# Feed-forward down projections with 14 of 22 contraction chunks done as seven block products in place of eight

## The chip, the cores and the metric

One core of one Trainium2 chip runs the whole program. The metric is the device time of one execution in microseconds, as the median of three runs. The kernel before takes 1678.13 us (1677.65 to 1678.68).

The engines are named as the profile names them: PE is TensorE's matmul (PEld its weight load), DVE is VectorE, ACT is ScalarE, POOL is GpSimd, SP is SyncE, which here only issues transfers.

## The reference

Two transformer-like blocks over 256 tokens of width 1024, all in float32. The change touches one function, the gated feed-forward, which is called four times (twice in each of two layers); its inner width is 2816, which is 22 chunks of 128.

```python
def swiglu(x, w_gu, w_down):
    g, u = jnp.split(x @ w_gu, 2, axis=-1)
    return (jax.nn.silu(g) * u) @ w_down

for i in range(DEPTH):        # DEPTH = 2
    h = h + 0.5 * swiglu(rmsnorm(h, ffn1_norm[i]), ffn1_w_gu[i], ffn1_w_down[i])
    ...                       # layer 0: state-space mixer, layer 1: neighbourhood attention
    h = h + 0.5 * swiglu(rmsnorm(h, ffn2_norm[i]), ffn2_w_gu[i], ffn2_w_down[i])
    ...                       # gated per-layer embedding
```

Behind them stands a second block (three attentions, a gated mix and an MLP), which the change leaves alone.

## The kernel before

**Precision.** Every large product is made of three. Each operand is split into a rounded part (`hi`) and the rest (`lo`), and PE accumulates hi·hi, hi·lo and lo·hi in one PSUM bank. A weight tile lands in one of four raw slots (`raw`, NRAW = 4); ACT copies it rounded into one of three slots (`whi`, NSPL = 3), DVE subtracts to get `wlo` (both of its operands, `raw` and `whi`, lie in SBUF), and PE uses both. A slot of `whi`/`wlo` is free when PE has released the tile three before it; a raw slot when both split parts of the tile four before it are done.

**The feed-forward.** The up projection runs in 11 steps `c`. In each, PE does two weight tiles of 24 matmuls (4 chunks x 2 token halves x 3), each 128x128 stationary by 512 columns. ACT applies the SiLU, DVE multiplies (`fa`), PE transposes the product (`turn_a`), and ACT and DVE split it into `aThi` and `aTlo`, 22 chunks of 128 x 256 tokens. The down projection (`down`) multiplies these by `w_down`: for each half `c` of the 1024 output columns five tiles of 4 chunks and one of 2, so 132 matmuls a half and 264 in all, into banks 6 and 7, then 2 and 3. Behind each half DVE adds 0.5 times the banks to the residual `h`, and PE turns `h` (`turn`) for the next stage, in the middle of the second half for the first columns.

**What sets the order.** Each engine has its own program, written out in order by the functions `sync`, `tensor`, `scalar`, `vector` and `gpsimd`, which wait for each other by semaphores. `take(label)` in ACT's and DVE's programs splits all tiles up to two behind the one named. POOL does only small things: row statistics, a few gate and table operations in the mixers.

Of the kernel before, what the change touches and what calls it, by code (L numbers as in the profile page):

```python
# [18 lines left out]
TILE = 2048  # L19

# [23 lines left out]
def constants():  # L44
# [30 lines left out]
    "a_weigh": "exps", "v_outputs": "yev yg yTlo", "a_outputs": "yThi ysq",  # L75
# [69 lines left out]
class Plan:  # L145


    def __init__(self):
        self.tiles, self.index = [], {}

    def add(self, label, pieces, a, b):
        self.index[label] = len(self.tiles)
        self.tiles.append((pieces, a, b))


def plan_of(dr):
    p = Plan()

    def ffn(i, up, down, extra=None):
# [5 lines left out]
        for c in range(2):  # L165
# [58 lines left out]
PREP = (8, 16, 24)  # L224
HALVES = 2 * len(PREP) + 2
# [129 lines left out]
def programs(dr, mem, banks, plan, ev):  # L355
# [11 lines left out]
    pool_tiles = set()  # L367

    def wview(name, n):
        _, a, b = plan.tiles[n]  # L370
        slots = NRAW if name == "raw" else NSPL
        return mem[name][:, n % slots, 0:a * b].rearrange("p (a b) -> p a b", a=a)

    def wflat(name, n, slots):
        _, a, b = plan.tiles[n]
        return mem[name][:, n % slots, 0:a * b]
# [117 lines left out]
    def sync(S):  # L494
# [3 lines left out]
        def load(n):  # L498
            pieces, a, b = plan.tiles[n]
            slot = wflat("raw", n, NRAW).rearrange("p (a b) -> p a b", a=a)  # L500
            if n >= NRAW:
                last = (n - NRAW,) if n - NRAW > 1 else (n - NRAW, 3)
                S.wait_ge(*at("w_hi", *last))
                S.wait_ge(*at("w_lo" if n - NRAW not in pool_tiles else "w_lo_p", *last))
            c = 0
            for src in pieces:
                wd = src.shape[2]
                e.dma_start(slot[:, :, c:c + wd], src).then_inc(*sig(f"d_w{n % NRAW}", n, by=16))
# [51 lines left out]
    def tensor(T):  # L560
# [13 lines left out]
        def take(*label):  # L574
# [5 lines left out]
            T.wait_ge(*at("w_lo_p" if n in pool_tiles else "w_lo", n))  # L580
# [115 lines left out]
        def closing_block(labels, bs, xhi, xlo, first, between=None):  # L696
# [6 lines left out]
            for t in range(2):  # L703
                for i, (label, hi, lo, kk) in enumerate(held):
                    nk = hi.shape[1]
                    for k in range(nk):
# [4 lines left out]
                        if between and t and i == 0 and k == 1:  # L711
                            between()
# [2100 lines left out]
```

## Time and profile before

| what | value |
|---|---|
| median of three runs | 1678.13 us |
| span of the profiled execution (first to last instruction) | 1676.1 us |
| PE busy | 1664.8 us, 99% |
| PEld / DVE / ACT / POOL busy | 85% / 64% / 54% / 5% |
| mean granted TensorE clock | 0.998 of full speed |
| mean DMA rate | 179 GB/s |

The busy share of an engine is an average over stages. The mean time of one matmul in the profile runs from its issue to its modelled end, and consecutive matmuls overlap, so the pace of PE is read from a stretch of many, not from that mean. The profiled execution's own time is its span of 1676.1 us; the median of the timed runs is 2.0 us above it.

### The profile page before, as it was taken

The numbers are of one execution on the slowest core, as the hardware profiler recorded it, in microseconds if no ns is written. First come the engines' busy times: TensorE is split into PE (matmuls) and PEld (weight loads), VectorE is DVE, ScalarE is ACT, GpSimd is POOL, SyncE is SP. The second block draws the span as 40 slices with busy tenths as digits, with TensorE's granted clock in tenths as the row PEclk, the third lists the DMA queues.
The fourth block names the chain that finished last, engine by engine and source line by source line (L and its number), as shares of the span: only waits on it lengthen the run. The fifth ranks groups of instructions, "written<-read, shape, count | busy, mean of one in ns | idle before, by whom it ended". The sixth has DMA issues, their size and how long they took to land.

```text
span 1676.1 us, 23021 instructions
## 1 busy us (share of the span) xinstructions
PE 1664.8 (99%) x9366; PEld 1426.7 (85%) x9366; DVE 1068.0 (64%) x1364; ACT 898.6 (54%) x1279; POOL 86.1 (5%) x79
## 2 busy tenths in 40 slices
PE   8999999999999999999999999999999999999998
PEld 6888899999788888888888778888889999988886
DVE  5554678999965545755457766555655577766643
ACT  5443566777864444744346665444553556564532
POOL 0000000000100000000007500000000000000000
PEclk9999999999999999999999999999999999999999
DMA  9655567666466554686555336655565533465551
GB/s 306 192 178 184 158 191 208 179 196 209 156 200 198 187 188 165 188 242 209 181 175 195 119 101 214 185 180 188 180 197 153 174 103 126 152 211 178 176 192 60
DMA packets 243978, 300.58 MB, mean 179 GB/s; under 512 B 9248, under 2 KB 175520, under 8 KB 243872
## 3 DMA queue, kind: packets, MB, share of 16 engines
q1 hardware_dynamic: 238224, 289.25, 54.5%
q10 hardware_dynamic: 5648, 9.85, 2.2%
q8 instruction: 75, 1.23, 0.3%
q14 instruction: 31, 0.25, 0.0%
HBM read 297.96 MB, written 1.11 MB: 178 GB/s over the span
## 4 chain that ended last, share of the span: by engine, by line
PE 99%; DVE 1%; DMA 0%; ACT 0%; ACTq 0%; DVEq 0%; issue 0%
PE bank L564 95%; PE bank L567 4%; DMA h<-in_x 0%; DVE wlo L1967 0%; DVE hTlo L1970 0%; DVE xn L1970 0%; DVE h L1970 0%; ACT hThi L1412 0%; DVE xn L2019 0%; DVEq L2740 0%; ACT xn L1409 0%; ACTq L1924 0%; ACTq L1923 0%; ACT L1920 0%; ACTq L2740 0%
## 5 line engine op out<-in xcount | busy, mean ns | idle before, releaser
L1967 DVE TENSOR_TENSOR wlo<-raw,whi 128x2048 fp32r<-128x2048 f32 (+2 forms) x284 | 622.4, 2195 | 326.5 <-ACT whi L1412 326.5
L1412 ACT ACTIVATE whi<-raw 128x2048 fp32r<-128x2048 f32 (+2 forms) x284 | 518.2, 1832 | 244.8 <-PE bank L564 240.9
L564 PE MATMUL bank<-whi,hThi 128*128 128x512 f32 x1056 | 420.7, 398 | 0.0
L564 PE MATMUL bank<-wlo,hThi 128*128 128x512 f32 x1056 | 412.3, 390 | 0.3 <-DVE wlo L1967 0.3
L564 PE MATMUL bank<-whi,hTlo 128*128 128x512 f32 x1056 | 396.8, 391 | 0.0
L564 PE MATMUL bank<-hThi,whi 128*128 128x256 f32 x888 | 253.3, 285 | 0.0
L564 PE MATMUL bank<-hThi,wlo 128*128 128x256 f32 x888 | 251.2, 283 | 0.0
L564 PE MATMUL bank<-hTlo,whi 128*128 128x256 f32 x888 | 251.2, 283 | 0.0
L564 PEld LDWEIGHTS bank<-whi,hThi 128*128 128x128 f32 x1056 | 198.6, 188 | 44.3 <-issue 6.0
L564 PEld LDWEIGHTS bank<-whi,hTlo 128*128 128x128 f32 x1056 | 198.5, 188 | 42.6 <-DVE hTlo L1970 0.3
L564 PEld LDWEIGHTS bank<-wlo,hThi 128*128 128x128 f32 x1056 | 198.8, 188 | 40.5 <-DVE wlo L1967 1.8
L564 PEld LDWEIGHTS bank<-hThi,whi 128*128 128x128 f32 x888 | 169.5, 191 | 3.6 <-issue 3.1
L564 PEld LDWEIGHTS bank<-hThi,wlo 128*128 128x128 f32 x888 | 169.5, 191 | 0.2
L564 PEld LDWEIGHTS bank<-hTlo,whi 128*128 128x128 f32 x888 | 169.5, 191 | 0.2
L564 PE MATMUL bank<-whi,aThi 128*128 128x512 f32 x352 | 137.8, 391 | 0.0
L564 PE MATMUL bank<-whi,aTlo 128*128 128x512 f32 x352 | 137.1, 389 | 0.0
L564 PE MATMUL bank<-wlo,aThi 128*128 128x512 f32 x352 | 137.0, 389 | 0.0
L1412 ACT ACTIVATE aThi<-bank 128x512 fp32r<-128x512 f32 x44 | 26.3, 598 | 155.1 <-PE bank L567 155.1
L1409 ACT ACTIVATE ftmp<-bank,st 128x256 f32<-128x256 f32 x88 | 41.5, 475 | 105.6 <-PE bank L564 105.5
L2564 POOL TENSOR_TENSOR st<-st,cst 128x1 f32<-128x1 f32 (+2 forms) x35 | 36.5, 1057 | 1147.4 <-DVE st L1992 1075.2
L1967 DVE TENSOR_TENSOR aTlo<-bank,aThi 128x512 fp32r<-128x512 f32 x44 | 30.4, 691 | 80.8 <-ACT aThi L1412 80.8
L564 PEld LDWEIGHTS bank<-whi,aTlo 128*128 128x128 f32 x352 | 66.1, 188 | 13.8
(222 smaller groups left out, 1883.4 us busy)
## 6 DMA issues: line engine op xcount, KB each, us to landing
raw<-in_ffn_w_gu SPq DMA_DIRECT2D x172, 512.0 KB, 4.9
raw<-in_ffn_w_down SPq DMA_DIRECT2D x40, 1024.0 KB, 5.0
raw<-in_w_in SPq DMA_DIRECT2D x30, 1024.0 KB, 5.2
raw<-in_ssd_w_in SPq DMA_DIRECT2D x16, 1024.0 KB, 5.6
raw<-in_ssd_w_in SPq DMA_DIRECT2D x32, 512.0 KB, 5.5
raw<-in_w_up SPq DMA_DIRECT2D x16, 1024.0 KB, 5.4
raw<-in_w_down SPq DMA_DIRECT2D x16, 1024.0 KB, 5.0
raw<-in_na_w_qkv SPq DMA_DIRECT2D x12, 1024.0 KB, 5.2
```

The lines of the kernel that those rows point to most:

```text
L564: return T.e.matmul(out, lhsT, rhs, start=start, stop=stop, skip_group_check=skip)
L567: return T.e.transpose(out, in_, ident)
L1409: return e.activation(out, in_, func, **kw)
L1412: return e.activation(out, in_, ACT.Identity, **kw)
L1967: return e.tensor_tensor(out, a, b, op)
L2564: return e.tensor_tensor(out, a, b, op)
```

## The change

Two chunks of the contraction, two token halves and two halves of the output columns make a 2 x 2 by 2 x 2 block product: eight block products, each of three matmuls. The changed kernel does it with seven, after Strassen and Winograd, for 7 pairs of chunks (PAIRS = 7, chunks 0 to 13) in each of the four feed-forwards. Chunks 14 to 21 are done as before (`rest`).

- The activation side needs four sums of blocks a pair. POOL makes them from an SBUF copy of the transposed product (`differences`: `araw` to `dsum`) in the up projection's first seven steps; ACT and DVE split them (`dThi`, `dTlo`).
- The weight side needs four sums of weight blocks a pair. A pair's weights land as one 128x2048 tile (`paired`). POOL makes the four sums of 512 columns (`sums`: one operation of 1024 columns, two of 512) into one of three buffers `ts0` to `ts2`; this is a tile of its own (`mixed`), split by ACT and DVE like a landed one. Of the paired tile three of four blocks are split (1536 columns), of the mixed one all four.
- PE does 9 matmuls for the paired tile and 12 for the mixed one. The seven products are accumulated over the pairs in banks 0, 1, 2, 4, 5, 6, 7 (bank 3 is used by `rest`), and merged at the end by DVE (`merged`) and two additions on POOL.
- The order of tiles in a down projection is now: `rest` (0,0) of 4 chunks; paired and mixed 0 and 1; `rest` (1,0) of 2 chunks; paired and mixed 2 to 6; `rest` (0,1), (1,1), (1,2) of 4, 4 and 2 chunks. The second half's turns of `h` move behind matmuls of the last two tiles.
- SP's load of the attention's table and of the second embedding's rows moves from the third feed-forward to a place between the tiles of the attention's projection.

DVE in the first feed-forward's down projection, before: the splits of the twelve tiles (`wlo`), and the additions to `h`.

```order
L1967 TENSOR_TENSOR aTlo<-bank,aThi 128x512 [waits s_aThi]
L1967 TENSOR_TENSOR wlo<-raw,whi 128x2048 [waits s_w_hi] x2
L1967 TENSOR_TENSOR wlo<-raw,whi 128x1024 [waits s_w_hi]
L1967 TENSOR_TENSOR wlo<-raw,whi 128x2048 [waits s_w_hi] x2
L1970 SCALAR_TENSOR_TENSOR h<-bank,h 128x512 [waits s_half]
```

The same place on DVE in the changed kernel; `ts` is a buffer that POOL has filled with sums.

```order
L2103 TENSOR_TENSOR wlo<-ts_74,whi 128x2048 [waits s_w_hi]
L2103 TENSOR_TENSOR aTlo<-bank,aThi 128x512 [waits s_aThi]
L2103 TENSOR_TENSOR wlo<-raw,whi 128x1536 [waits s_w_hi]
L2103 TENSOR_TENSOR wlo<-ts_75,whi 128x2048 [waits s_w_hi]
L2103 TENSOR_TENSOR wlo<-raw,whi 128x1024 [waits s_w_hi]
L2103 TENSOR_TENSOR wlo<-raw,whi 128x1536 [waits s_w_hi]
L2103 TENSOR_TENSOR wlo<-ts_76,whi 128x2048 [waits s_w_hi]
```

From there the pair of 1536 and 2048 columns repeats to the seventh pair. The splits of a down projection go from twelve tiles to nineteen.

POOL in and around the first feed-forward, before: nothing between the row statistics and the mixer's gates.

```order
L2564 TENSOR_TENSOR st<-st,cst 128x1 [waits s_d_c,s_ms]
L2564 TENSOR_TENSOR st<-st,cst 128x1 [waits s_ms] x3
L2564 TENSOR_TENSOR gate<-gate 128x512 [waits s_v_weigh,s_a_outputs]
```

POOL there in the changed kernel, from the last activation sums into the weight sums.

```order
L2742 TENSOR_TENSOR dsum<-araw 128x256 [waits s_dTlo,s_araw]
L2742 TENSOR_TENSOR dsum<-araw,dsum 128x128 [waits s_g_differences] x2
L2742 TENSOR_TENSOR ts_74<-raw 128x1024 [waits s_dTlo,s_d_w3]
L2742 TENSOR_TENSOR ts_74<-ts_74,raw 128x512 [waits s_g_sums] x2
L2742 TENSOR_TENSOR ts_75<-raw 128x1024 [waits s_w_rel,s_d_w0]
L2742 TENSOR_TENSOR ts_75<-ts_75,raw 128x512 [waits s_g_sums] x2
L2742 TENSOR_TENSOR ts_76<-raw 128x1024 [waits s_d_w2]
L2742 TENSOR_TENSOR ts_76<-ts_76,raw 128x512 [waits s_g_sums] x2
```

The first pair's sums wait for the last activation sum to be split (buffer `ts0` overlays it), the second pair's for PE's last matmul of the up projection (`ts1` and `ts2` overlay the normalized input), and from the fourth pair on each waits for the split of the mixed tile three before it.

```diff
-            for y in range(6):
-                nk = min(4, 22 - 4 * y)
-                p.add(("down", i, c, y), [wsrc(down, 4 * y, nk, c * 512, 512)], nk, 512)
+        def rest(c, y):
+            k0, nk = REST[c, y]
+            p.add(("down", i, c, y), [wsrc(down, k0, nk, c * 512, 512)], nk, 512)
+        rest(0, 0)
+        for j in range(PAIRS):
+            p.add(("paired", i, j), [wsrc(down, 2 * j, 2, 512, 512), wsrc(down, 2 * j, 2, 0, 512)], 2, 1024)
+            p.add(("mixed", i, j), None, 4, 512)
+            if j == 1:
+                rest(1, 0)
+        rest(0, 1)
+        rest(1, 1)
+        rest(1, 2)
...
+REST = {(0, 0): (14, 4), (0, 1): (18, 4), (1, 0): (14, 2), (1, 1): (16, 4), (1, 2): (20, 2)}
...
+            q, slot = plan.raw_of[n], wview("raw", n)
+            if q >= NRAW:
+                m = plan.raws[q - NRAW]
+                last = (m,) if m > 1 else (m, 3)
                 S.wait_ge(*at("w_hi", *last))
-                S.wait_ge(*at("w_lo" if n - NRAW not in pool_tiles else "w_lo_p", *last))
+                S.wait_ge(*at("w_lo", *last))
+                if labels[m][0] == "paired":
+                    S.wait_ge(*at("tsum", *labels[m][1:]))
...
-            down(("down", i), aThi, aTlo, 6, r + 1, lambda: turn_a(10))
+            mixed_down(i, r + 1, lambda: turn_a(10))
+        def mixed_down(i, r, turn_last):
+            aThi, aTlo, dThi = mem["aThi"], mem["aTlo"], mem["dThi"]
+            tok = (slice(0, P), slice(P, 256))
+            def block_of(k, t):
+                return aThi[:, k, tok[t]], aTlo[:, k, tok[t]]
+            def difference(j, x):
+                return dThi[:, j, x, :], dTlo(j)[:, x, :]
+            def three_products(b, stationary, hi, lo, start, stop):
+                xh, xl = stationary
+                mm(banks[b], xh, hi, start, False)
+                mm(banks[b], xh, lo, False, False)
+                return mm(banks[b], xl, hi, False, stop)
+            def rest(c, y, bs, starts):
+                k0, nk = REST[c, y]
+                label = ("down", i, c, y)
+                hi, lo = take(*label)
+                T.wait_ge(*at("aTlo", i, (k0 + nk - 1) // 2))
+                for k in range(nk):
+                    for t in range(2):
+                        last = three_products(bs[t], block_of(k0 + k, t), hi[:, k, :], lo[:, k, :], starts[t] and k == 0, False)
+                last.then_inc(*sig(*named(label)))
+            def seven(j):
+                first, final = j == 0, j == PAIRS - 1
+                hi, lo = take("paired", i, j)
+                T.wait_ge(*at("aTlo", i, j))
+                T.wait_ge(*at("dTlo", i, j))
+                three_products(0, block_of(2 * j, 0), hi[:, 0, 512:1024], lo[:, 0, 512:1024], first, final)
+                three_products(2, difference(j, 2), hi[:, 1, 0:512], lo[:, 1, 0:512], first, False)
+                three_products(6, block_of(2 * j + 1, 0), hi[:, 1, 512:1024], lo[:, 1, 512:1024], False, False).then_inc(
+                    *sig("w_rel", "paired", i, j))
+                hi, lo = take("mixed", i, j)
+                if first:
+                    clear(4)
+                three_products(4, difference(j, 0), hi[:, 0, :], lo[:, 0, :], first, final)
+                three_products(5, block_of(2 * j, 1), hi[:, 1, :], lo[:, 1, :], first, final)
+                three_products(1, difference(j, 1), hi[:, 2, :], lo[:, 2, :], first, final)
+                three_products(7, block_of(2 * j + 1, 1), hi[:, 3, :], lo[:, 3, :], False, False).then_inc(*sig("w_rel", "mixed", i, j))
+            clear(6, 7)
+            rest(0, 0, (6, 7), (True, True))
+            turn_last()
+            clear(0, 1, 2, 3, 5)
+            for j in range(PAIRS):
+                seven(j)
+                if j == 1:
+                    rest(1, 0, (2, 3), (False, True))
+            for b, event in ((0, "um"), (1, "um"), (4, "h12p"), (5, "wm")):
+                empties[b] = (event, i)
+            closing_block([("down", i, 0, 1)], (6, 7), aThi, aTlo, REST[0, 1][0])
+            residual_in(r, 0, (6, 7))
+            held, k0 = [], REST[1, 1][0]
+            for y in (1, 2):
+                hi, lo = take("down", i, 1, y)
+                held += [(hi[:, k, :], lo[:, k, :], y) for k in range(REST[1, y][1])]
+            T.wait_ge(*at("aTlo", i, 10))
+            for t in range(2):
+                for k, (hi, lo, y) in enumerate(held):
+                    last = three_products(2 + t, block_of(k0 + k, t), hi, lo, False, k == len(held) - 1)
+                    if t == 0 and k == 2:
+                        turn(r, 0, 0)
+                    if t == 0 and k == 3:
+                        turn(r, 1, 0)
+                    if t and r == 1 and k == 1:
+                        turn(1, 0, 1)
+                    if t and k == REST[1, 1][1] - 1:
+                        last.then_inc(*sig(*named(("down", i, 1, 1))))
+                last.then_inc(*sig(*half(("down", i, 1, 2), t)))
+            residual_in(r, 1, (2, 3))
...
-                copy(flat(aThi[:, 2 * c:2 * c + 2, :]), banks[4 + c % 2]).then_inc(*sig("aThi", i, c))
+                b = banks[4 + c % 2]
+                if c >= PAIRS:
+                    copy(flat(aThi[:, 2 * c:2 * c + 2, :]), b).then_inc(*sig("aThi", i, c))
+                    return
+                if c >= 2:
+                    A.wait_ge(*at("dsum", i, c - 2))
+                copy(mem["araw"][:, c % 2, :], b).then_inc(*sig("araw", i, c))
+                copy(aThi[:, 2 * c, 0:P], b[:, 0:P])
+                copy(aThi[:, 2 * c + 1, :], b[:, 256:512]).then_inc(*sig("aThi", i, c))
+            def high_d(c):
+                A.wait_ge(*at("dsum", i, c))
+                d = mem["dsum"][:, c % 2, :]
+                copy(aThi[:, 2 * c, P:256], d[:, 0:P])
+                copy(flat(mem["dThi"][:, c, :, :]), d[:, P:512]).then_inc(*sig("dThi", i, c))
+            def mixed_down(r):
+                take("down", i, 0, 0)
+                high_a(10)
+                for j in range(PAIRS):
+                    take("paired", i, j)
+                    take("mixed", i, j)
+                    if j == 1:
+                        take("down", i, 1, 0)
+                A.wait_ge(*at("w_rel", "paired", i, PAIRS - 1))
+                copy(flat(mem["ftmp"][:, :, :]), banks[0], scale=0.5).then_inc(*sig("root", i))
+                take("down", i, 0, 1)
+                take("down", i, 1, 1)
...
+            def low_d(c):
+                V.wait_ge(*at("dThi", i, c))
+                d = mem["dsum"][:, c % 2, :]
+                tt(aTlo[:, 2 * c, P:256], d[:, 0:P], f(aThi[:, 2 * c, P:256]), ALU.subtract)
+                tt(flat(dTlo(c)), d[:, P:512], f(flat(mem["dThi"][:, c, :, :])), ALU.subtract).then_inc(*sig("dTlo", i, c))
+            def merged():
+                um, wm = flat(mem["ftmp"][:, :, :]), flat(fa[:, :, :])
+                V.wait_ge(*at("root", i))
+                stt(h[:, 0, chunk(0)], banks[0], 0.5, h[:, 0, chunk(0)], ALU.mult, ALU.add).then_inc(*sig("h11", i))
+                V.wait_ge(*at("w_rel", "mixed", i, PAIRS - 1))
+                stt(um, banks[1], 0.5, um, ALU.mult, ALU.subtract).then_inc(*sig("um", i))
+                stt(h[:, 0, chunk(1)], banks[4], 0.5, h[:, 0, chunk(1)], ALU.mult, ALU.add).then_inc(*sig("h12p", i))
+                V.wait_ge(*at("um", i))
+                stt(wm, banks[5], 0.5, um, ALU.mult, ALU.add).then_inc(*sig("wm", i))
+                stt(h[:, 1, chunk(1)], banks[4], 0.5, h[:, 1, chunk(1)], ALU.mult, ALU.add).then_inc(*sig("h22p", i))
+                V.wait_ge(*at("wm", i))
+                tt(h[:, 1, chunk(0)], h[:, 1, chunk(0)], wm, ALU.subtract).then_inc(*sig("h21", i))
...
+            def mixed_down(r):
+                take("down", i, 0, 0)
+                low_a(10)
+                for j in range(PAIRS):
+                    take("paired", i, j)
+                    take("mixed", i, j)
+                    if j == 1:
+                        take("down", i, 1, 0)
+                merged()
+                take("down", i, 0, 1)
+                V.wait_ge(*at("h21", i))
+                for t in range(2):
+                    residual(r, t, 0, half(("down", i, 0, 1), t), 6 + t, 0.5)
+                take("down", i, 1, 1)
+                early_quarters(r)
+                V.wait_ge(*at("h22", i))
+                for t in range(2):
+                    residual(r, t, 1, half(("down", i, 1, 2), t), 2 + t, 0.5)
+                    if r == 1 and t == 0:
+                        low(1, 0, 1)
+                        mean_square(1, 0)
+                if r == 1:
+                    scaled(0)
+                take("down", i, 1, 2)
...
+        def differences(i, c):
+            a, d = mem["araw"][:, c % 2, :], mem["dsum"][:, c % 2, :]
+            pairs = lambda x: x.rearrange("p (x c) -> p x c", x=2)
+            outer = bass.AP(a.tensor, a.offset, [list(list(a.ap)[0]), [384, 2], [1, P]])
+            G.wait_ge(*at("araw", i, c))
+            if c >= 2:
+                G.wait_ge(*at("dTlo", i, c - 2))
+            tt(pairs(d[:, 0:256]), a[:, P:256].unsqueeze(1).to_broadcast([P, 2, P]), outer, ALU.subtract).then_inc(*sig("dpair", i, c))
+            G.wait_ge(*at("dpair", i, c))
+            tt(d[:, 256:384], a[:, 384:512], d[:, 0:P], ALU.subtract).then_inc(*sig("droot", i, c))
+            G.wait_ge(*at("droot", i, c))
+            tt(d[:, 384:512], a[:, 256:384], d[:, 256:384], ALU.subtract).then_inc(*sig("dsum", i, c))
+        def sums(i, j):
+            n = tile["paired", i, j]
+            w, o = mem["raw"][:, plan.raw_of[n] % NRAW, :], mem[f"ts{j % 3}"][:, :]
+            halves = lambda x: x.rearrange("p (x c) -> p x c", x=2)
+            G.wait_ge(*landed(n))
+            if j >= 3:
+                G.wait_ge(*at("w_lo", tile["mixed", i, j - 3]))
+            elif j:
+                G.wait_ge(*at("w_rel", "up", i, 10, 1))
+            else:
+                G.wait_ge(*at("dTlo", i, PAIRS - 1))
+            tt(halves(o[:, 0:1024]), halves(w[:, 512:1536]), w[:, 0:512].unsqueeze(1).to_broadcast([P, 2, 512]), ALU.add).then_inc(*sig("tfirst", i, j))
+            G.wait_ge(*at("tfirst", i, j))
+            tt(o[:, 1024:1536], o[:, 0:512], w[:, 1024:1536], ALU.add).then_inc(*sig("tsecond", i, j))
+            G.wait_ge(*at("tsecond", i, j))
+            tt(o[:, 1536:2048], o[:, 1024:1536], w[:, 1536:2048], ALU.add).then_inc(*sig("tsum", i, j))
+        def ffn(i, extra=None):
+            for c in range(PAIRS):
+                differences(i, c)
+                if c == 2 and extra is not None:
+                    ple_rstd(extra)
+            for j in range(PAIRS):
+                sums(i, j)
+            G.wait_ge(*at("h12p", i))
+            tt(h[:, 0, chunk(1)], h[:, 0, chunk(1)], flat(mem["ftmp"][:, :, :]), ALU.add).then_inc(*sig("h12", i))
+            G.wait_ge(*at("wm", i))
+            G.wait_ge(*at("h22p", i))
+            tt(h[:, 1, chunk(1)], h[:, 1, chunk(1)], flat(mem["fa"][:, :, :]), ALU.add).then_inc(*sig("h22", i))
...
+    put("araw", [P, 2, 512], F32, z + 64 * 1024)
+    put("dsum", [P, 2, 512], F32, z + 68 * 1024)
+    put("ts0", [P, TILE], F32, z + 64 * 1024)
+    put("ts1", [P, TILE], F32, hT0)
+    put("ts2", [P, TILE], F32, hT0 + 8 * 1024)
+    put("dThi", [P, PAIRS, 3, P], F32R, a0)
+    put("dTloA", [P, 5, 3, P], F32R, z + 56 * 1024)
+    put("dTloB", [P, PAIRS - 5, 3, P], F32R, z + 72 * 1024)
```

## Rows read from the trace of the kernel before

**Rows 1.** The page: busy time; and the chain that ended last.

```profile
PE 1664.8 (99%) x9366; PEld 1426.7 (85%) x9366; DVE 1068.0 (64%) x1364; ACT 898.6 (54%) x1279; POOL 86.1 (5%) x79
PE 99%; DVE 1%; DMA 0%; ACT 0%; ACTq 0%; DVEq 0%; issue 0%
```

**Rows 2.** The chain, first feed-forward's down projection: start us, us, what.

```profile
131.61 10.93 PE bank L564 x48
142.54 0.44 PE bank L567 x4
142.98 29.96 PE bank L564 x132
172.94 0.88 PE bank L567 x8
```

**Rows 3.** Windows, that stage: us, then busy us of each engine, clock, DMA, GB/s.

```profile
137.10:198.80 61.70, 61.70 (x282) 51.13 (x282) 27.77 (x29) 25.24 (x32) 0.23 (x1) 1.00 0.57 175
```

**Rows 4.** Groups by form (page 5's columns): a matmul of the stage; splits of weights.

```profile
L564 PE MATMUL bank<-whi,aThi 128*128 128x512 f32 x352 | 137.8, 391 | 0.0
L1967 DVE TENSOR_TENSOR wlo<-raw,whi 128x2048 fp32r<-128x2048 f32 x262 | 601.7, 2299 | 303.9 <-ACT whi L1412 303.9
L1967 DVE TENSOR_TENSOR wlo<-raw,whi 128x1024 fp32r<-128x1024 f32 x12 | 14.7, 1223 | 18.8 <-ACT whi L1412 18.8
L1412 ACT ACTIVATE whi<-raw 128x2048 fp32r<-128x2048 f32 x262 | 500.1, 1913 | 208.4 <-PE bank L564 204.5 <-DMA cum<-ct 3.2 <-DMA raw<-in_ffn_w_gu 0.7
```

**Rows 5.** Timeline, POOL alone, a gate operation of 512 columns, twice.

```profile
453.31 1.30 POOL L2564 TENSOR_TENSOR gate<-gate 128x512 f32<-128x512 f32 x1 [9.14 <-DVE EW L1967]
458.58 3.21 POOL L2564 TENSOR_TENSOR gate<-gate 128x512 f32<-128x512 f32 x1 [3.97 <-ACT gate L1409]
```

**Rows 6.** Timeline of DVE under the second of them.

```profile
458.35 2.28 DVE L1967 TENSOR_TENSOR wlo<-raw,whi 128x2048 fp32r<-128x2048 f32 x1
460.56 0.86 DVE L1970 SCALAR_TENSOR_TENSOR xTs<-xTs,prm,bank 128x256 f32<-128x256 f32 x2
```

**Rows 7.** Timeline of POOL and DVE, a POOL operation of 1024 columns.

```profile
1375.95 3.14 POOL L2564 TENSOR_TENSOR oS<-oT,oS 128x1024 fp32r<-128x1024 f32 x1 [156.57 <-ACT oS L1412]
...
1374.56 2.29 DVE L1967 TENSOR_TENSOR wlo<-raw,whi 128x2048 fp32r<-128x2048 f32 x1 [1.06 <-ACT whi L1412]
1376.77 0.68 DVE L1967 TENSOR_TENSOR gts<-bank,hwb 128x512 f32<-128x512 f32 x1
```

**Rows 8.** Timeline of POOL, table operations of 256 columns, back to back.

```profile
895.95 7.29 POOL L2564 TENSOR_TENSOR bm<-tb,cst 128x256 f32<-128x256 f32 x8
906.39 14.15 POOL L2564 TENSOR_TENSOR bm<-tb,cst 128x256 f32<-128x256 f32 x12
```

**Rows 9.** Timeline of DVE under these two.

```profile
896.68 2.75 DVE L1967 TENSOR_TENSOR wlo<-raw,whi 128x2048 fp32r<-128x2048 f32 x1
...
907.15 5.46 DVE L1967 TENSOR_TENSOR wlo<-raw,whi 128x2048 fp32r<-128x2048 f32 x2
...
915.04 2.85 DVE L1967 TENSOR_TENSOR wlo<-raw,whi 128x2048 fp32r<-128x2048 f32 x1
```

**Rows 10.** Groups by form: DVE's additions to the residual.

```profile
L1970 DVE SCALAR_TENSOR_TENSOR h<-bank,h 128x512 f32<-128x512 f32 x20 | 13.3, 685 | 23.1 <-PE bank L564 23.1
```

**Rows 11.** Timeline of PE at the start of the program.

```profile
5.11 0.63 PE L567 MATMUL bank<-cst,h 128*128 128x128 f32 x4 [0.26 <-DMA h<-in_x]
8.24 1.11 PE L567 MATMUL bank<-cst,h 128*128 128x128 f32 x4 [2.50 <-DMA h<-in_x]
```

**Rows 12.** Windows there (granted clock behind POOL's busy time).

```profile
6.00:9.00 3.00, 0.76 (x4) 0.73 (x5) 0.61 (x3) 1.66 (x5) 0.00 (x0) 0.84 1.03 353
9.00:12.00 3.00, 3.00 (x9) 1.89 (x8) 2.55 (x8) 2.61 (x7) 0.00 (x0) 0.59 1.07 369
12.00:15.00 3.00, 3.00 (x18) 2.29 (x17) 1.50 (x3) 1.06 (x5) 0.00 (x0) 1.00 1.05 379
```

**Rows 13.** DMA issues: KB each, median us from issue to landing.

```profile
raw<-in_ffn_w_down SPq DMA_DIRECT2D x40, 1024.0 KB, 5.0
```

More of the change, by code:

```diff
@@ L366, in programs, with columns_of_tile, wsplit, wsource @@
     nabank, thbank = na_banks(), three_banks()
-    pool_tiles = set()
     def wview(name, n):
         _, a, b = plan.tiles[n]
-        slots = NRAW if name == "raw" else NSPL
-        return mem[name][:, n % slots, 0:a * b].rearrange("p (a b) -> p a b", a=a)
-    def wflat(name, n, slots):
+        slot = plan.raw_of[n] % NRAW if name == "raw" else n % NSPL
+        return mem[name][:, slot, 0:a * b].rearrange("p (a b) -> p a b", a=a)
+    labels = list(plan.index)
+    def columns_of_tile(n):
         _, a, b = plan.tiles[n]
-        return mem[name][:, n % slots, 0:a * b]
+        return slice(512 if labels[n][0] == "paired" else 0, a * b)
+    def wsplit(name, n):
+        return mem[name][:, n % NSPL, columns_of_tile(n)]
+    def wsource(n):
+        if labels[n][0] == "mixed":
+            return mem[f"ts{labels[n][2] % 3}"][:, :]
+        return mem["raw"][:, plan.raw_of[n] % NRAW, columns_of_tile(n)]
+    def landed(n):
+        if labels[n][0] == "mixed":
+            return at("tsum", *labels[n][1:])
+        return at(f"d_w{plan.raw_of[n] % NRAW}", n)
+    def dTlo(c):
+        return mem["dTloA"][:, c, :, :] if c < 5 else mem["dTloB"][:, c - 5, :, :]
     def rstd(r, t):
@@ L542, in sync @@
         e.dma_start(cst[:, 130:NCST], dr["cst"][:, 130:NCST]).then_inc(*sig("d_c2", by=16))
-        for n in range(2, len(plan.tiles)):
+        for n in plan.raws[2:]:
             if n == tile["yout", 7] + 5:
                 pos(0)
-            if n == tile["up", 2, 0, 0] + 8:
+            if n == tile["qkv", NA_CHUNKS[1], 0]:
                 table()
-            if n == tile["down", 2, 0, 0]:
                 pos(1)
@@ L1975, in ahead @@
                 V.ready += 1
-                if n in pool_tiles:
-                    continue
                 V.wait_ge(*at("w_hi", n))
-                tt(wflat("wlo", n, NSPL), wflat("raw", n, NRAW), f(wflat("whi", n, NSPL)), ALU.subtract).then_inc(*sig("w_lo", n))
+                tt(wsplit("wlo", n), wsource(n), f(wsplit("whi", n)), ALU.subtract).then_inc(*sig("w_lo", n))
         split4 = lambda x: x.rearrange("p (a b) -> p a b", a=4)
@@ new lines, in mixed_down @@
+            def mixed_down(r):
[12 more added lines that the diff above has]
+                take("down", i, 1, 1)
+                early_quarters(r)
+                V.wait_ge(*at("h22", i))
[4 more added lines that the diff above has]
+                        mean_square(1, 0)
+                if r == 1:
+                    scaled(0)
+                take("down", i, 1, 2)
+                if r == 1:
+                    mean_square(1, 1)
+                    low(1, 1, 1)
+                    scaled(1)
+                else:
+                    late_quarters(r)
@@ L2564, in tt @@
             return e.tensor_tensor(out, a, b, op)
-        def ahead(m):
-            while G.ready < min(m, len(plan.tiles)):
-                n = G.ready
-                G.ready += 1
-                if n in pool_tiles:
-                    G.wait_ge(*at("w_hi", n))
-                    tt(wflat("wlo", n, NSPL), wflat("raw", n, NRAW), f(wflat("whi", n, NSPL)), ALU.subtract).then_inc(*sig("w_lo_p", n))
-        def take(*label):
-            ahead(tile[label] + NSPL)
         def rstds(r):
@@ L2637, in three @@
             for what, n in three_steps():
-                if what == "gate" and n % 2 == 0:
-                    take("gate", n // 2)
-                elif what == "keep" and n in (3, 7):
+                if what == "keep" and n in (3, 7):
                     br = n // 4
```

106 lines of the change are left out of this document (47 added, 59 removed).

## The prediction

> **What bounds the kernel now.** I read the page first. PE is busy 99% of the span, and the chain that ended last is PE for 99% of it [rows 1], so the kernel is as long as its matmuls, and what shortens PE's list shortens the kernel as long as PE isn't made to wait. Second, the pace of PE. The mean matmul of 512 columns is shown with 391 ns [rows 4], but these overlap; the chain in the first down projection has 132 of them in 29.96 us and 48 in 10.93 us [rows 2], which is 0.227 us each. A sum made with 391 ns would promise 33 us; it is the wrong figure. Third, the stage itself: in the 61.7 us of the first down projection DVE is busy 27.8, ACT 25.2 and POOL 0.2 us, at a granted clock of 1.00 [rows 3]. The four down projections have the same program. Fourth, how POOL and DVE behave when both work, as POOL gets real work here for the first time.
>
> **The matmuls.** A pair of chunks goes from 24 matmuls to 21. 3 x 7 pairs x 4 feed-forwards = 84 matmuls x 0.227 us = 19.1 us less. All lie on the chain. The transposes stay in number.
>
> **The splits.** A pair had two thousand columns of weights to split; now 1536 of the landed tile and 2048 of the sums. A split of 2048 holds DVE for 2.21 us (from 458.35 to the next start at 460.56 [rows 6]); one of 1024 about 1.15 (1223 ns [rows 4], less the 0.07 by which starts overlap ends). 1536 columns aren't in the trace: between 1.15 and 2.21, I take the middle, 1.67. So DVE has 3.9 us a pair, and ACT, at 1.91 us for 2048 columns [rows 4], somewhat less. PE now takes 21 x 0.227 = 4.77 us a pair. DVE alone would fit.
>
> **POOL's sums.** An operation of 512 columns takes 1.30 us undisturbed [rows 5]. One of 1024 columns took 3.14 us, of which 0.82 lay under DVE's running split, which ended at 1376.77 [rows 7]: 2.32 us are its own; twice the 512 would be 2.6. The changed operation repeats one input, which no row shows; I take 2.32 and keep 2.6. A pair is then 2.32 + 2 x 1.29 = 4.9 us, up to 5.2. Alone this too would nearly fit beside PE's 4.77, as the first pair is summed early.
>
> **Both together.** They don't overlap. The 512-column operation that started 0.23 us behind a DVE split took 3.21 us and ended at 461.79, that is 1.23 us after the split had let go [rows 5, 6]. Eight table operations took 7.29 us with one split among them, twelve took 14.15 us with three [rows 8, 9]. With 0.635 us each (7.29 less 2.21, by eight) twelve and three splits make 7.62 + 6.63 = 14.25 us: the sum, not the larger. The other way the splits grow from 2.28 to 2.75 and 2.85 us, by what was left of a running POOL operation [rows 9]. An operation of DVE with one input in PSUM is not held (0.68 us for `gts` under POOL's 1024 columns [rows 7]). All weight splits read `raw` or `ts` and `whi`, both in SBUF, and POOL reads SBUF. The Trainium skill says this as a rule that speaks against the change (SBUF — State Buffer, Who interferes with whom): the port pair shared by the two is an exclusive lock, taken by a DVE operation with two SBUF inputs against one of GpSimd that reads SBUF, and the second blocks until the first ends. By that rule, the trace agrees: 1.23 us after the lock came free.
>
> So a pair costs 4.9 + 3.9 = 8.8 us of this shared resource against 4.77 us of PE. I count from PE's last matmul of the up projection, where the second pair's sums may start, to PE's start on the seventh mixed tile. POOL: pairs 2 to 7, 6 x 4.9 = 29.4 us. DVE: seven mixed tiles 15.5, six paired tiles 10.0, the short tile 1.15, so 26.6 us. Behind the last sum ACT must round it before DVE can subtract, 1.9 us in which neither works. Together 57.9 us. PE alone would be there after 24 matmuls, a turn, 12 matmuls, six pairs and nine matmuls: 5.45 + 0.44 + 2.72 + 28.6 + 2.04 = 39.3 us. The wait is 18.6 us, x 4 = +74.4 us. It should come as waits of PE for `wlo`, 1 to 4 us before a mixed tile. Loads don't add to it: a 1 MB tile lands in 5.0 us [rows 13], its slot is free several pairs ahead, and the three sum buffers are reused three pairs later.
> Where the page GPSIMD Engine Reference of the Trainium skill (Elementwise — side-by-side cycle accounting) is taken in place of the rows, 4497 ns for 2048 columns, a pair's sums are an estimated 4.5 us, and the total would be about 10 us lower; no run here shows that form undisturbed.
>
> **The end of the stage.** From PE's start on the seventh mixed tile it is 2.7 us for that tile and 5.45 us for 24 matmuls, 8.2 us, until PE needs the last tile's split. DVE has by then two splits (4.4 us), six operations of the merge (3.7 us; 685 ns for such an addition [rows 10], starts closer) and this 1024-column split (1.15), together 9.3 us, and up to 1.3 us more if one of POOL's two additions holds it: 1 to 2.4 us late. I take 2, x 4 = +8 us. The next stage's turns then have 24 matmuls behind them, enough cover.
>
> **The clock.** Before, it never fell within the body. At the start PE did little and idled 2.50 us before 8.24 [rows 11], and the granted clock was 0.84, then 0.59, then 1.00 once PE was busy again [rows 12], so near its lower level (1.2 GHz) for part of that row. The waits forecast here are as long, so some matmuls will run at the lower level. While PE waits anyway that costs nothing; what counts is the last tile and the first matmuls behind it. Bounds 0 and the full stage (below); by the nearest row I take 2 us, x 4 = +8 us.
>
> **Costed at nothing.** The activation sums in the up projection: three POOL operations a step (0.7 us and less each), two more copies on ACT and two more subtractions on DVE, beside 10.93 + 0.44 us of PE [rows 2]. If a split were late by one POOL operation in every step it would be 0.7 x 28 = 20 us, but a split has two tiles, 10.9 us, of cover. The table's load is moved to among the attention's tiles; four raw slots are 22 us of PE work, and it is needed later; exposed, its 2.75 MB at 5.0 us a MB [rows 13] would be 14 us. ACT's copy and the waits for POOL's additions sit under the last two tiles.
>
> **The sum.** 1676.1 - 19.1 + 74.4 + 8 + 8 = 1747.4 us of span; the median of the runs lies 2.0 us above the span, so 1749 us.
>
> **Rivals.**
> First, not slower but faster: POOL and DVE overlap here. For it: DVE's PSUM-reading operations aren't held, and the total needs only to shrink from 57.9 to below 39.3 us, as it would if more than two thirds of POOL's time ran under DVE. POOL alone needs 29.4 + 1.9 + 2.2 = 33.5 us, PE is never late, and the time is 1676.1 - 19.1 + 4 + 2 = 1663 us. Against it: six out of six meetings in the rows add up [rows 5 to 9]. Chance 0.08.
> Second, the clock decides: the waits hold the clock low through the stage. 183 matmuls of 512 columns at 1.2 GHz are 0.427 us each, 78 us in place of 57.9 + 2.7, so +18 us a stage and about 1813 us. Against it: a slow PE is a busy one, and in the row in which PE is busy throughout the clock stands at 1.00 again [rows 12]. Chance 0.08.
> Third, the exclusion holds but the waits are a third of those forecast, since sums with a repeated input read less and are shorter, or run further ahead: 1749 - 50 = about 1699 us. Chance 0.07.
>
> **How the numbers follow.** Forecast 0.77. Its own bounds: 2.6 for 2.32 us (+7), 1536 columns at 1.5 or 1.8 us (-4, +3), the end of the stage 0 to 4 us each (±8), the clock 0 to 8 us each (-8, +24). The range 1700 to 1785 reaches to the edge of the third rival and leaves out the first and the second. Within 0.2% (3.4 us, what a measurement here can tell from no change) 0.02; faster 0.09, by the first rival; slower 0.89.
>
> **What would show it.** PE busy down to about 94%, with 60 to 80 us of waits for `wlo` in four blocks; POOL's 1024-column sums at 2.3 us alone and 4 to 4.5 when they meet a split; a distance of 8.5 to 9 us between mixed tiles; 21 matmuls in 4.77 us. I am wrong if the mixed tiles come every 5 us, or if the clock's row in these stages is far below 0.9.

## The result, and the profile after the change

The changed kernel takes 1737.66 us (median of 4 runs, 1736.54 to 1739.04), the kernel before 1677.89 us (4 runs, 1677.38 to 1678.68): a ratio of 1.0356, 95% interval 1.0341 to 1.0371. The forecast was 1749, with a range of 1700 to 1785. The profiled execution has a span of 1734.7 us, 58.6 more than before.

The page after, in the order of [rows 1]: busy time, then the engines' shares of the chain that ended last.

```profile
PE 1667.0 (96%) x9282; PEld 1415.7 (82%) x9282; DVE 1206.6 (70%) x1500; ACT 968.9 (56%) x1423; POOL 376.0 (22%) x255
PE 83%; POOL 12%; DVE 4%; ACT 1%; issue 0%; DMA 0%; ACTq 0%; DVEq 0%; POOLq 0%
```

PE has 84 matmuls less and is yet busy for 2.2 us longer, and POOL, not on the chain before, holds 12% of it. What PE waited for (us in total, times, longest):

```profile
PE bank L602 <- DVE wlo L2103: 52.8, 29, 3.4
PE bank L602 <- issue: 3.9, 8, 0.6
```

The second line belongs to the first: its waits end with a paired tile's split too (in the first stage DVE's split ends at 147.88 and PE starts at 147.98). These 56.7 us don't pay for the slowdown alone: the span grew by 58.6 and the absent matmuls should have taken 19.1 off it, so 77.7 us have to be found. The other 21 are in PE's busy time: 1667.0 against 1664.8 - 19.1 = 1645.7 is 21.3 us more for the work that is left. An estimated 9 us of this are only the edges of the 37 waits: the last matmul ahead of one counts with its whole record of 0.39 us, where the next would have started after 0.23, and behind it the second matmul starts 0.31 after the first. The rest is slow matmuls, as windows of the first down projection show (us, busy us of PE, PEld, DVE, ACT, POOL, granted clock, DMA share, GB/s; the first is the stretch of [rows 3]):

```profile
137.10:198.80 61.70, 49.90 (x200) 38.42 (x199) 48.01 (x21) 28.78 (x20) 50.40 (x18) 0.94 0.38 123
168.00:172.00 4.00, 4.00 (x11) 3.14 (x12) 2.50 (x1) 0.34 (x1) 3.92 (x3) 0.57 0.00 0
184.00:188.00 4.00, 3.30 (x9) 2.66 (x10) 3.31 (x2) 0.00 (x0) 3.92 (x2) 0.68 0.00 0
```

POOL is busy 50.4 us of the 61.7 and DVE 48.0. Both figures hold the time in which one blocks the other, so together they make 98 us of "work" in 62 us, and neither engine looks full on its own. Behind a wait the granted clock falls to 0.57 (0.50 is 1.2 GHz, 1.00 is 2.4 GHz) and PE's matmuls stretch; since PE would otherwise have waited longer for the next split, this only moves time from "waiting" to "busy".

The chain of the stage (start us, us, what), from the end of the up projection on:

```profile
131.18 5.51 PE bank L602 x24
...
136.82 2.43 POOL ts L2742
...
185.77 2.68 POOL ts L2742
188.48 1.93 ACT whi L1520
190.43 6.70 DVE wlo L2103 x3
...
203.20 2.32 PE bank L602 x9
```

In the place of 132 unbroken matmuls [rows 2], the chain is POOL's from 136.82 to 188.45, then ACT's rounding, then DVE's last four splits with the merge between them. PE waits for these splits: it starts the seventh mixed tile at 192.87 (timeline of PE) and is held up again, for the last split, until 203.20.

```profile
192.87 0.47 PE L602 MATMUL bank<-whi,dThi 128*128 128x512 f32 x1 [1.55 <-DVE wlo L2103]
```

The timeline of POOL has the sums with their lengths (start us, us, what):

```profile
136.82 2.42 POOL L2742 TENSOR_TENSOR ts<-raw 128x1024 f32<-128x1024 f32 x1 [11.09 <-PE bank L602]
...
171.59 2.40 POOL L2742 TENSOR_TENSOR ts<-raw 128x1024 f32<-128x1024 f32 x1
174.07 5.98 POOL L2742 TENSOR_TENSOR ts<-ts,raw 128x512 f32<-128x512 f32 x2
180.02 2.38 POOL L2742 TENSOR_TENSOR ts<-raw 128x1024 f32<-128x1024 f32 x1
...
199.00 1.29 POOL L2742 TENSOR_TENSOR h<-h,ftmp 128x512 f32<-128x512 f32 x1 [10.55 <-DVE h L2106]
```

and that of DVE over the same stretch:

```profile
173.61 2.53 DVE L2103 TENSOR_TENSOR wlo<-ts,whi 128x2048 fp32r<-128x2048 f32 x1 [3.12 <-ACT whi L1520]
176.07 2.84 DVE L2103 TENSOR_TENSOR wlo<-raw,whi 128x1536 fp32r<-128x1536 f32 x1
182.03 2.52 DVE L2103 TENSOR_TENSOR wlo<-ts,whi 128x2048 fp32r<-128x2048 f32 x1 [3.13 <-ACT whi L1520]
...
190.43 2.29 DVE L2103 TENSOR_TENSOR wlo<-ts,whi 128x2048 fp32r<-128x2048 f32 x1 [3.12 <-ACT whi L1520]
```

The engines take turns in a strict order. POOL's 1024 columns run alone, 2.38 us, while DVE waits 3.13 us for its next source. Two splits then enter among POOL's two 512-column sums, which take 5.98 us (from 174.07 on) in place of 2 x 1.29, the length of such an addition undisturbed (the row at 199.00). The mixed splits come 182.03 - 173.61 = 8.42 us apart, against 4.77 us in which PE uses up a pair.

Groups by form, for the whole program (busy us, mean ns | idle before):

```profile
L2103 DVE TENSOR_TENSOR wlo<-ts,whi 128x2048 fp32r<-128x2048 f32 x28 | 81.9, 2926 | 44.3 <-ACT whi L1520 44.3
L2742 POOL TENSOR_TENSOR ts<-ts,raw 128x512 f32<-128x512 f32 x56 | 154.7, 2762 | 4.4
```

A split of 2048 columns went from 2299 ns [rows 4] to 2926, and a 512-column sum takes 2762 against 1.30 us alone [rows 5]. These two means in a list of groups are what an exclusion looks like.

### The profile page after: what moved, and what is told of

It is laid out like the page before. It is cut to its first block, busy times and chain, and to the rows that moved or that the text cites. A ratio compares the mean times of both kernels' runs of the same rounds, so it can differ in the third digit from the quotient of the medians.

```text
span 1734.7 us, 23453 instructions
## 1 busy us (share of the span) xinstructions
PE 1667.0 (96%) x9282; PEld 1415.7 (82%) x9282; DVE 1206.6 (70%) x1500; ACT 968.9 (56%) x1423; POOL 376.0 (22%) x255
## 4 chain that ended last, share of the span: by engine, by line
PE 83%; POOL 12%; DVE 4%; ACT 1%; issue 0%; DMA 0%; ACTq 0%; DVEq 0%; POOLq 0%
PE bank L602 80%; POOL ts L2742 12%; PE bank L605 4%; DVE wlo L2103 2%; DVE h L2106 0%; ACT whi L1520 0%; DMA h<-in_x 0%; DVE fa L2106 0%; DVE ftmp L2106 0%; DVE rTlo L2106 0%; DVE hTlo L2106 0%; DVE xn L2106 0%; DVE h L2103 0%; ACT hThi L1520 0%; ACT rThi L1520 0%
## 5 line engine op out<-in xcount | busy, mean ns | idle before, releaser
L2103 DVE TENSOR_TENSOR wlo<-raw,whi 128x2048 fp32r<-128x2048 f32 (+2 forms) x284 | 646.8, 2283 | 213.3 <-ACT whi L1520 213.3
L1520 ACT ACTIVATE whi<-raw 128x2048 fp32r<-128x2048 f32 (+2 forms) x284 | 506.5, 1790 | 163.7 <-PE bank L602 160.0
L2742 POOL TENSOR_TENSOR ts<-ts,raw 128x512 f32<-128x512 f32 x56 | 154.7, 2762 | 4.4
L2103 DVE TENSOR_TENSOR wlo<-ts,whi 128x2048 fp32r<-128x2048 f32 x28 | 81.9, 2926 | 44.3 <-ACT whi L1520 44.3
L602 PE MATMUL bank<-whi,aThi 128*128 128x512 f32 x240 | 98.6, 411 | 8.3 <-DVE wlo L2103 4.4
L1520 ACT ACTIVATE whi<-ts 128x2048 fp32r<-128x2048 f32 x28 | 53.7, 1916 | 89.7 <-POOL ts L2742 78.9
L2742 POOL TENSOR_TENSOR ts<-raw 128x1024 f32<-128x1024 f32 x28 | 77.2, 2757 | 119.8 <-DMA raw<-in_ffn_w_down 75.4
L602 PE MATMUL bank<-whi,aTlo 128*128 128x512 f32 x240 | 95.9, 400 | 0.0
L602 PE MATMUL bank<-wlo,aThi 128*128 128x512 f32 x240 | 95.8, 399 | 0.0
```

What stands on the lines that cost most here:

```text
L602: return T.e.matmul(out, lhsT, rhs, start=start, stop=stop, skip_group_check=skip)
L1520: return e.activation(out, in_, ACT.Identity, **kw)
L2103: return e.tensor_tensor(out, a, b, op)
L2742: return e.tensor_tensor(out, a, b, op)
```

## The experiments

The theory: POOL's sums and DVE's splits exclude each other, and the shared time paces the stage. Its rivals: POOL is simply too slow, the order of the splits is what is late, or the clock takes the time. Runs 1 to 4 share one kernel before (1678.07 us, 13 runs), runs 5 to 7 another set of it (1678.39 us, 14 runs).

**Run 1: POOL as busy as now, but only writing.**

```
- tt(halves(o[:, 0:1024]), halves(w[:, 512:1536]), ...).then_inc(*sig("tfirst", i, j))
+ e.memset(o[:, 0:2048], 0.01).then_inc(*sig("tfirst", i, j))
(the same in place of the second and third sum)
```

> The changed kernel, but POOL's three weight-sum operations of a pair each write 2048 columns of a constant into the same buffer and read nothing; all waits, buffers, splits and matmuls stay. The weight sums are left out. Theory (POOL's reads and DVE's two-input splits exclude each other): no exclusion is left in the down projections, DVE's splits of the mixed tiles go back from a mean of 2.93 us to 2.3, PE isn't late for the mixed tiles, and the time is that of the fewer matmuls plus the late last split, 1676 - 19 + 4 x 1 to 2 + 2 = 1660 to 1667 us. Rival (POOL's own pace and the chain sum, ACT, DVE set the time, whatever POOL reads): if three writes take about the 5 us of the three sums, the time stays near 1738 us; the mixed tiles stay 8.4 us apart.

Measured: 1675.23 us (8 runs, 1671.78 to 1678.22), ratio 0.9983 (0.9973 to 0.9993). POOL and DVE in the first stage of this kernel (timeline):

```profile
162.66 1.82 POOL L2841 MEMSET ts<- 128x2048 f32 x1
...
163.82 2.29 DVE L2103 TENSOR_TENSOR wlo<-ts,whi 128x2048 fp32r<-128x2048 f32 x1 [0.71 <-ACT whi L1520]
166.12 1.76 DVE L2103 TENSOR_TENSOR wlo<-raw,whi 128x1536 fp32r<-128x1536 f32 x1
168.59 2.29 DVE L2103 TENSOR_TENSOR wlo<-ts,whi 128x2048 fp32r<-128x2048 f32 x1 [0.71 <-ACT whi L1520]
```

POOL now works 3 x 1.82 = 5.5 us a pair, more than the sums' own 5.0, yet DVE's splits are back at 2.29 us and come every 4.77 us, PE's own pace. 62 us are gone. So it isn't POOL's length, nor the semaphores between the engines: it is that POOL reads while DVE splits. That both inputs of the split must lie in SBUF for this isn't tested by this run; [rows 7], where an operation with one input in PSUM isn't held, speak for it. The Trainium skill has this distinction (SBUF — State Buffer, Who interferes with whom): a DVE instruction with two SBUF inputs contends with a GpSimd one that reads SBUF and not with one that only writes it. The trace agrees, with 2.29 us beside writes against 2.93 beside sums.

The time missed its expectation by about 8 us. PE's waits are for the last split of the stage, 2.4 us in each of four stages where 1 to 2 were expected, and its matmuls behind it show the rest (waits; timeline of PE; window there):

```profile
PE bank L602 <- DVE wlo L2103: 10.4, 6, 2.4
...
652.90 0.66 PE L602 MATMUL bank<-whi,aThi 128*128 128x512 f32 x1 [2.40 <-DVE wlo L2103]
...
656.34 0.44 PE L602 MATMUL bank<-whi,aTlo 128*128 128x512 f32 x1
...
652.00:655.00 3.00, 2.10 (x5) 1.73 (x6) 3.00 (x4) 0.51 (x1) 0.00 (x0) 0.67 0.36 96
```

The nine matmuls from 652.90 on take 3.7 us in place of 2.3: the granted clock fell to 0.67 behind the wait of 2.40 us. The waits of 2.40 us in the third and fourth stage were followed by a lower clock too (0.66 and 0.54 over 3 us), the wait of 2.37 us in the first by matmuls at full pace, and the runs spread over 6.4 us; which waits are followed by a lower clock stays open.

**Run 2: the sums on DVE.** They stand in the vector program, in front of the mixed tile's split one pair earlier; the first pair's stand in the last step of the up projection.

```
+ if labels[n][0] == "mixed" and labels[n][2] + 1 < PAIRS:
+     sums(labels[n][1], labels[n][2] + 1)
...
+ if c == 10:
+     sums(i, 0)
```

> The changed kernel with all weight sums on DVE, the next pair's ahead of the split of a mixed tile; POOL keeps the activation sums and two additions. Theory: DVE then has 3.75 us of splits and 1.15 + 2 x 0.61 = 2.4 us of sums a pair, 6.15 us against 8.4 now and 4.77 of PE. From the end of the up projection to the seventh mixed tile 14 + 26 + 1 to 2 = 41 to 42 us against 56.0 now and 39.3 of PE; minus 14.3 us a stage, 1738 - 57 = about 1680 us, near the kernel before. Rival (DVE, the busier engine, is the bound by itself and POOL helped): more work on DVE makes it slower than 1738 us.

Measured: 1708.25 us (4 runs), ratio 1.0179 (1.0164 to 1.0194). DVE's timeline:

```profile
165.18 2.29 DVE L2103 TENSOR_TENSOR wlo<-ts,whi 128x2048 fp32r<-128x2048 f32 x1
167.38 1.75 DVE L2103 TENSOR_TENSOR wlo<-raw,whi 128x1536 fp32r<-128x1536 f32 x1
169.05 1.22 DVE L2103 TENSOR_TENSOR ts<-raw 128x1024 f32<-128x1024 f32 x1
170.31 1.42 DVE L2103 TENSOR_TENSOR ts<-ts,raw 128x512 f32<-128x512 f32 x2
171.64 2.29 DVE L2103 TENSOR_TENSOR wlo<-ts,whi 128x2048 fp32r<-128x2048 f32 x1
```

One engine does all the work of two and the kernel is 29 us faster than with a helper: a pair costs 6.46 us in place of 8.42, since DVE adds 2048 columns in 2.6 us where POOL needs 5.0. The direction bears out the theory; the size missed by 28 us. The expectation had PE on the seventh mixed tile 41 to 42 us behind the up projection, and that tile's split was ready only at 184.18, 47 us behind: 0.3 us more a pair (6.46 against 6.15), holes in which DVE waits for ACT early in the stage (one of 1.39 us ahead of 158.61), and a low clock behind the late last split in three stages of four. What each is worth wasn't measured apart; run 4 bears on the last.

**Run 3: the last split ahead of the merge.** The sums stay on POOL.

```
  um, wm = flat(mem["ftmp"][:, :, :]), flat(fa[:, :, :])
+ ahead(tile["down", i, 0, 1] + NSPL)
  V.wait_ge(*at("root", i))
```

> The changed kernel with one step moved: DVE splits the stage's last tile (1024 columns) ahead of the merge instead of behind it. Theory: PE's wait of 2.2 us at 200.95 for this split goes in each of four stages, and at most 0.3 us of a later wait for the turned residual comes in its place: 1738 - 8 = 1730 us. Rival: the merge is what PE needs next, so the wait only moves to the turns: 1738 us.

Measured: 1730.62 us (4 runs, 1730.29 to 1731.08), ratio 1.0311 (1.0296 to 1.0327). 7 us, as expected: the late last split is real, and an eighth of the loss; the order of this split isn't what cost the rest. In the first stage half of its lateness of 2.0 us is the same exclusion again, as the timelines of POOL and DVE in the changed kernel show:

```profile
200.59 1.38 POOL L2742 TENSOR_TENSOR h<-h,fa 128x512 f32<-128x512 f32 x1 [0.31 <-issue]
...
200.76 2.29 DVE L2103 TENSOR_TENSOR wlo<-raw,whi 128x1024 fp32r<-128x1024 f32 x1
```

The split of 1024 columns takes 2.29 us where it takes 1.22 undisturbed [rows 4], as POOL's second addition of the merge reads SBUF beside it. Ahead of the merge it meets none of POOL's additions.

**Run 4: both edits of runs 2 and 3.**

> Both edits of the last two kernels. Theory: they add, 1680 - 8 = 1672 us, 6 us below the kernel before. What is left above 1676 - 19 + 2 = 1659 is DVE's 6.15 us a pair against PE's 4.77, some 2 to 3 us a stage. Rival (the merge or the clock holds the rest): 1680 us or more.

Measured: 1693.43 us (4 runs, 1690.75 to 1694.8), ratio 1.0086 (1.0069 to 1.0103). Against run 2 this is 15 us less, twice what the same edit gave in run 3. Most of it is waiting time, as PE's waits in run 2, then run 4, show:

```profile
PE bank L602 <- DVE wlo L2103: 35.2, 22, 2.4
...
PE bank L602 <- DVE wlo L2103: 25.3, 17, 1.9
```

The last split came 2.4 us late in every stage of run 2, but 1.89, 0.32, 0.30 and 1.89 us in the changed kernel, so there was more to gain. These 9.9 us and 4.0 us less of PE's busy time (1659.9 against 1655.9) make the 14.0 us between the two profiled spans. Windows just behind the last split, first and second stage, show where the 4.0 us come from: of run 2,

```profile
197.00:200.00 3.00, 3.00 (x12) 2.37 (x10) 0.78 (x2) 0.00 (x0) 0.00 (x0) 0.54 0.93 243
672.00:675.00 3.00, 3.00 (x9) 2.22 (x9) 2.44 (x2) 0.00 (x0) 0.00 (x0) 0.50 0.95 271
```

and of run 4:

```profile
197.00:200.00 3.00, 3.00 (x18) 2.47 (x17) 2.21 (x7) 2.83 (x11) 0.00 (x0) 1.00 1.16 293
668.00:671.00 3.00, 3.00 (x18) 2.48 (x17) 3.00 (x5) 2.82 (x11) 0.00 (x0) 1.00 0.51 190
```

A granted 0.54 and 0.50 became 1.00, and 12 and 9 matmuls in 3 us became 18. With the wait its low clock goes. The expectation missed by 21 us; it stood on that of run 2, which missed by 28.

**Run 5: run 1 with the last split first.**

> The kernel with POOL's weight-sum operations turned into writes of a constant (the weight sums are left out), and with the stage's last split ahead of the merge. With the writes alone the mixed tiles came every 4.77 us and PE still waited 2.2 to 2.4 us for the last split in each stage, and behind that wait nine matmuls took up to 3.88 us in place of 2.3 at a granted clock of 0.67 to 0.76. Theory: both go together, 1675 - 4 x 2.2 - 4 x 1.2 = about 1661 us, which is the span before less 19.1 us, plus 0.6 us a stage for the waits at seven more tiles. Rival: the clock's loss belongs to the denser DVE and POOL work and not to PE's wait; then only 9 us go and it is 1666 us or more.

Measured: 1661.22 us (4 runs, 1660.22 to 1662.48), ratio 0.9897 (0.9883 to 0.991), as expected; the rival (1666 us or more) is out: moving the split took away the wait and the slow matmuls behind it. The chain in the first stage of this kernel:

```profile
142.18 43.68 PE bank L602 x192
```

192 matmuls in 43.68 us are 0.2275 each, without a break. So 17.2 us is what the seven products in place of eight are worth when nothing else is in the way, against 19.1 counted; the changed kernel pays 76 us on top of this. Run 1 and this one leave out work, so it is a bound, not a version to use.

**Runs 6 and 7: five pairs in place of seven.** The two chunk pairs set free go back to ordinary tiles, spread among the pairs, so that between its first and its last pair a stage has 60 matmuls of ordinary tiles in place of 12, with time for the splits. In all PE has 6 matmuls more a stage than in the changed kernel. Run 6 has the sums on DVE, run 7 on POOL; both have the last split first and compute the whole reference.

```
- PAIRS = 7
+ PAIRS = 5
+ MID = {0: (1, 0), 1: (0, 2), 2: (1, 3)}     # ordinary tiles behind pairs 0, 1, 2
```

> Five pairs in place of seven, sums on DVE, the last split ahead of the merge, and the ordinary tiles spread: one of 2 chunks behind pair 0, of 4 behind pairs 1 and 2. 60 matmuls less, 13.7 us. Theory: a pair with its sums costs DVE 6.46 us (as with the sums on DVE before) against 4.77 of PE, an ordinary tile of 4 chunks 2.2 against 5.46, so DVE makes up behind each spread tile what it loses in a pair; PE waits at most 1 us a stage, no clock loss. 1678 - 13.7 + 4 x 0.6 = 1667 us, 0.6% below the kernel before. Rival: the waits stay, since splits can run only three tiles ahead: 1678 us or more.

> As the last, but the sums stay on POOL. Theory (exclusion): to the last mixed tile POOL's 4 x 4.9 and DVE's 22.4 us add up to 42 us, with ACT's 1.9 us 43.9, against 40.7 of PE: a wait of about 3 us a stage over the kernel with the sums on DVE, about 1680 us. Rival (only the number and order of the tiles matter): 1667 us, as with the sums on DVE.

Measured: run 6 1670.99 us (5 runs, 1670.07 to 1671.32), ratio 0.9955 (0.9941 to 0.9968), 0.4% faster than the kernel before and 4 us above its expectation; run 7 1674.87 us (9 runs, 1673.23 to 1675.4), ratio 0.9976 (0.9967 to 0.9986). PE's waits in run 6, then run 7:

```profile
PE bank L603 <- DVE wlo L2107: 3.7, 5, 0.8
...
PE bank L603 <- DVE wlo L2107: 4.6, 6, 1.0
```

and the splits of the sums, in the same order (groups by form):

```profile
L2107 DVE TENSOR_TENSOR wlo<-ts,whi 128x2048 fp32r<-128x2048 f32 x20 | 45.7, 2286 | 2.8 <-ACT whi L1524 2.8
...
L2107 DVE TENSOR_TENSOR wlo<-ts,whi 128x2048 fp32r<-128x2048 f32 x20 | 58.0, 2898 | 12.1 <-ACT whi L1524 12.1
```

The exclusion is there in run 7 as in the changed kernel (2898 ns), but the ordinary tiles between the pairs give PE work to do meanwhile. Run 7 came out 5 us below its expectation, as its waits are hardly longer than those of run 6. It is still 3.9 us slower than run 6, and the waits hold only 0.9 of that; the rest wasn't followed. Against the same kernels with seven pairs the gain is 22 us with the sums on DVE (run 4) and 56 us with them on POOL (run 3).

## Why the prediction came out as it did

Its mechanism is shown: the exclusion by run 1, and that the shared time costs more than the order of the last split by runs 2 and 3. Of the terms, two missed: the clock's 8 us, which came to nothing, and the wait at the seventh mixed tile, 6.9 us too large since a split holds POOL for less than was charged.

- **The matmuls, -19.1 us.** 0.2275 us each stands (run 5's chain). Run 5 as a whole gained 17.2; the 1.9 us between them weren't followed.
- **POOL's sums, 4.9 us a pair.** 1024 columns take 2.40 us and 512 take 1.29 undisturbed: 5.0 us. The repeated input costs nothing that shows. The figure of the Trainium skill (GPSIMD Engine Reference, Elementwise — side-by-side cycle accounting) for one addition of 2048 columns led to an estimate of 4.5 us a pair; the trace has 5.0 in three operations, and the measurement decides.
- **The splits, 3.9 us a pair.** Start to start they are 2.20 and 1.67 us in run 2 (165.18, 167.38, 169.05), as forecast. What one holds POOL for is less: 8.42 us from split to split less 5.0 of sums leaves 3.4. This step missed: I charged a split's whole distance from start to start, and by this difference some 0.2 us of each lies beside POOL's work. A pair costs 8.4 and not 8.8 us.
- **The wait at the seventh mixed tile, 18.6 us a stage.** From the up projection's last matmul (131.18 + 5.51 = 136.69) to PE's start at 192.87 it is 56.2 us in place of 57.9, so 16.9 us of wait, and 67.5 in place of 74.4 in all. That is 6.9 us of the 14.9 by which the sum was too high; the clock's term below is the other 8. It came out only some 11 us too high as the sum left out 2.2 us and the median lay 3.0 us above the span in place of 2.0.
- **The end of the stage, 2 us.** PE's last matmul ahead of the wait and its first behind it (timeline of PE, first stage):

```profile
200.93 0.39 PE L602 MATMUL bank<-whi,aTlo 128*128 128x512 f32 x1
203.20 0.47 PE L602 MATMUL bank<-whi,aThi 128*128 128x512 f32 x1 [1.89 <-DVE wlo L2103]
```

It runs out at 200.93 + 0.23, so it is short by 2.0 us. Run 3 got 7.0 us back for four stages. That POOL's addition might hold this split was forecast, and it did, for 1.07 us (2.29 against 1.22).
- **The clock, 2 us a stage.** It fell, as forecast, to 0.57 and 0.68, but here it cost about nothing. The third stage shows why (window, then PE's start behind the last split):

```profile
900.00:908.00 8.00, 6.82 (x23) 5.47 (x24) 8.00 (x8) 3.86 (x4) 0.69 (x1) 0.79 0.61 199
...
911.53 0.47 PE L602 MATMUL bank<-whi,aThi 128*128 128x512 f32 x1 [0.30 <-DVE wlo L2103]
```

Here the seventh tile's matmuls did run slowly, at a granted 0.79, and the wait for the last split shrank from the first stage's 1.89 us to 0.30. DVE sets when the stage ends either way: from PE's start on the third pair to its start behind the last split it is 45.8 us in every stage (157.38 to 203.20, 640.21 to 686.06, 865.69 to 911.53, 1192.32 to 1238.14), though the last split came 1.89 us late in two of them and 0.3 us in the others. I had added two terms of 2 us a stage that cover each other; one of them alone was right. A low clock cost time where nothing late came behind it, as behind the last split in runs 1 and 2; in the changed kernel it stood at 1.00 there.
- **PE's busy share, 94% forecast and 96% measured,** and 52.8 us of waits for `wlo` for 60 to 80: both miss by the same 21.3 us of busy time, slow matmuls and the edges of waits, which the forecast had counted as waits.
- **Costed at nothing.** The first stage's up projection ends at 136.69, 0.4 us before its place in the kernel before, so the activation sums and the table's load aren't late.

With the terms measured in the first stage the sum is 1676.1 - 19.1 + 67.5 + 8 + 0 = 1732.5 us against a span of 1734.7. The 2.2 us left weren't followed; in the first stage the part behind 203.20 (10.4 us to the last matmul) is about 1 us longer than counted. Of the rivals, overlap (1663) and the clock as the cause (1813) are excluded by 8.42 us between mixed tiles and by full pace in the rows in which PE works on, and waits of a third (1699) by 56.2 us.

## What to carry to other kernels

Before work goes to POOL as a free helper, ask what it reads while DVE subtracts or adds two SBUF tensors: the two then share one time, and a sum that POOL does in 5.0 us costs more than the 2.6 us that DVE would need for it itself. Add both engines' times per unit of work and hold that against PE's time for the unit (here 8.4 against 4.77 us); if it doesn't fit, take fewer of the cheap units and put ordinary ones between them (run 6: 7.4 us faster than before, where the same kernel with seven pairs, run 4, was 15 slower, and the changed kernel 60). Where a low clock and a late input fall together, count the later, not both.

## What the runs showed of the hardware beyond the forecast

- POOL filling a tile of 2048 fp32 columns takes 1.82 us and doesn't hold DVE's two-input subtractions (2.29 us beside it).
- Waits of PE of the same 2.4 us in one execution were followed by a lower granted clock three times of four and by full pace once: 0.54 to 0.67 in run 1, 0.50 to 0.54 in run 2. In the changed kernel waits of 2.13 and 3.34 us for mixed tiles were followed by 0.57 and 0.68.
- A split that meets POOL's sums is 0.64 us longer in its record (2926 against 2286 ns), but POOL's loss is the larger: a 512-column sum goes from 1.29 to 2.76 us in the mean.
